# Two modulated norms of the third block made in halves of 256 tokens, with the units beside them

## The edit

The last unit ahead of each norm (`ple_last`, `w_last`) and the first unit behind it (`lora0`, `ffn_first`) are computed in two halves of 256 tokens, each half in a bank of its own. The sums, root, reciprocal, spread and the norm's tiles are made for tokens 0 to 255 and then for tokens 256 to 511, in banks 7 and 6. The sums of the first half stand on TensorE after three of the last unit's four half tiles, its spread within the fourth. The small unit `misc` (tokens' gates and a key part) moves to bank 5, the second unit of `ffn_up0` (`ffn_next`) to banks 4 and 5, and GpSimd instead of VectorE subtracts to make the low part of that unit's weights. The value tiles of the second norm lie in `qx` instead of `T`. The diff is cut to its core:

```diff
-                (f"ple_proj{l}", 1, 8), (f"ple_gate{l}", 4, 2)]
-    out += [("lora0", 1, 2), ("misc", 1, 1), ("lora1", 3, 2), ("mla_kv", 1, 8), ("mla_q0", 1, 0),
+                (f"ple_proj{l}", 1, 8)]
+        out += [(f"ple_gate{l}", 4, 2)] if l + 1 < DEPTH else [(f"ple_gate{l}", 3, 2), ("ple_last", 1, 4)]
+    out += [("lora0", 1, 4), ("misc", 1, 1), ("lora1", 3, 2), ("mla_kv", 1, 8), ("mla_q0", 1, 0),
             ("mla_q1", 1, 0), ("mla_q2", 1, 4), ("gate_mla0", 1, 2), ("gate_mla1", 3, 2), ("nsa_c", 1, 2), ("nsa_q", 2, 2),
-            ("nsa_kv", 2, 2), ("out_mla", 2, 4), ("gate_nsa0", 1, 2), ("gate_nsa1", 3, 2), ("out_nsa", 2, 4), ("w_out", 4, 2)]
+            ("nsa_kv", 2, 2), ("out_mla", 2, 4), ("gate_nsa0", 1, 2), ("gate_nsa1", 3, 2), ("out_nsa", 2, 4), ("w_out", 3, 2), ("w_last", 1, 4),
+            ("ffn_first", 1, 4), ("ffn_next", 1, 2)]
     for c, tiles in enumerate(CHUNKS_2):
-        out += [(f"ffn_up{c}", tiles, 2), (f"ffn_down{c}", 4, 2)]
+        out += [(f"ffn_up{c}", tiles - (0 if c else 2), 2), (f"ffn_down{c}", 4, 2)]
...
-            b = i % {"gate_b0": 2, "gate_b1": 2, "gate_mla1": 1, "gate_nsa1": 1}.get(name, 4)
+            b = i % {"gate_b0": 2, "gate_b1": 2, "gate_mla1": 1, "gate_nsa1": 1}.get(name, 4) + {"misc": 5, "ffn_next": 4}.get(name, 0)
...
+            n = ST["ffn_next"][0]
+            pool.wait_ge(sem("hi_made"), n + 1)
+            pool.tensor_tensor(w_lo[n % 2][:, :], raw[n % 2][:, :], w_hi[n % 2][:, :].bitcast(F32), ALU.subtract)\
+                .then_inc(sem("lo_made"), 1)
...
+            def square_half(k, half, *ready):
+
+                act.wait_ge(*ready)
+                act.wait_ge(sem("sq_added"), added + k - 2)
+                act.activation(half_of(pT[k % 2], half), half_of(h[:, k, :], half), ACT.Square)\
+                    .then_inc(sem("sq_made"), 1)
+
+            def std_half(half):
+
+                nonlocal added
+                added += 9 * half
+                act.wait_ge(*c.next("norm_summed"))
+                r = slice(2 * half, 2 * half + 2)
+                act.activation(small[:, 16 + 2 * half:18 + 2 * half], ps[7 - half][:, r], ACT.Sqrt, scale=1.0 / D,
+                               bias=C("eps")).then_inc(sem("std_made"), 1)
+
+            def high_half(half, ks, shift, value):
+                for k in ks:
+                    x_high(half_of(a_hi[:, k, :], half), half_of(value[k % 2], half), func=ACT.Identity,
+                           bias=mod[:, shift + k:shift + k + 1])
...
+            square(4, sem("ple_added"), full - 1)
             act.dma_start(wsmall[:, 0:256], cmp_w2).then_inc(sem("small_loaded"), 16)
-            norm_std()
-            norm_high(shift=0)
+            split(n + 1, g)
+            tanh_half(6, 0)
+            square(5, sem("ple_added"), full)
+            tanh_half(7, 0)
+            square_half(6, 0, sem("ple_added"), full + 1)
+            square_half(7, 0, sem("ple_added"), full + 2)
+            tanh_half(6, 1)
+            std_half(0)
+            square_half(6, 1, sem("ple_added"), full + 3)
+            high_half(0, range(4), 0, T[2:])
+            tanh_half(7, 1)
+            square_half(7, 1, sem("ple_added"), full + 4)
+            high_half(0, range(4, 7), 0, T[2:])
+            std_half(1)
+            high_half(0, (7,), 0, T[2:])
+            n, g, _, _ = ST["lora0"]
+            split(n + 1, g)
+            high_half(1, range(KT), 0, T[2:])
...
+            square_half(6, 0, *evacuated(g))
+            square_half(7, 0, *evacuated(g + 1))
+            std_half(0)
+            square_half(6, 1, *evacuated(g + 2))
+            high_half(0, range(4), 24, value)
+            square_half(7, 1, *evacuated(g + 3))
+            high_half(0, range(4, 7), 24, value)
+            std_half(1)
+            high_half(0, (7,), 24, value)
+            high_half(1, range(2), 24, value)
+            n, g, _, _ = ST["ffn_first"]
+            split(n + 1, g)
+            high_half(1, range(2, KT), 24, value)
...
+            def values_half(half, ks, gains, shift, value):
+
+                if ks[0] == 0:
+                    dve.wait_ge(*c.next("norm_spread"))
+
+                def make(k):
+                    dve.scalar_tensor_tensor(half_of(value[k % 2], half), half_of(h[:, k, :], half), gains(k),
+                                             half_of(ps[7 - half], half), ALU.mult, ALU.mult)\
+                        .then_inc(sem("value_made"), 1)
+                make(ks[0])
+                for k in ks:
+                    if k + 1 in ks:
+                        make(k + 1)
+                    dve.wait_ge(*c.next("xhi_made"))
+                    x_done(dve.scalar_tensor_tensor(half_of(a_lo[:, k, :], half), half_of(value[k % 2], half),
+                                                    mod[:, shift + k:shift + k + 1],
+                                                    half_of(a_hi[:, k, :], half).bitcast(F32), ALU.add, ALU.subtract))
...
+            def gate_half(t, half):
+                at = g + 2 * half + t - 6
+                dve.wait_ge(*tile_done(at))
+                dve.tensor_tensor(half_of(T[t % 2], half), half_of(bank(at), 0), half_of(spread, half), ALU.mult)\
+                    .then_inc(bank_free(at), 1)
+
+            def add_half(t, half):
+                v, to = half_of(T[2 + t % 2], half), half_of(h[:, t, :], half)
+                dve.wait_ge(*c.next("ple_tanh"))
+                seq(dve.scalar_tensor_tensor(v, half_of(T[t % 2], half), 1.0, half_of(proj[:, t, :], half),
+                                             ALU.add, ALU.mult))
+                dve.scalar_tensor_tensor(to, v, 0.5, to, ALU.mult, ALU.add).then_inc(sem("ple_added"), 1)
+
+            gated_add(5)
+            add_square(4)
+            split(n + 1)
+            gate_half(6, 0)
+            add_square(5)
+            gate_half(7, 0)
+            add_half(6, 0)
+            add_half(7, 0)
+            add_square_half(6, 0)
+            add_square_half(7, 0)
+            gate_half(6, 1)
+            add_half(6, 1)
+            recip_half(0)
+            values_half(0, range(4), gains, 0, T[2:])
+            gate_half(7, 1)
+            add_half(7, 1)
+            add_square_half(6, 1)
+            add_square_half(7, 1)
+            values_half(0, range(4, KT), gains, 0, T[2:])
+            recip_half(1)
+            n, g, _, _ = ST["lora0"]
+            split(n + 1)
+            values_half(1, range(KT), gains, 0, T[2:])
...
+            split(n + 1)
+            out_half(6, 0)
+            add_square(5)
+            out_half(7, 0)
+            add_square_half(6, 0)
+            add_square_half(7, 0)
+            out_half(6, 1)
+            recip_half(0)
+            values_half(0, range(4), gains, 24, value)
+            out_half(7, 1)
+            add_square_half(6, 1)
+            add_square_half(7, 1)
+            values_half(0, range(4, KT), gains, 24, value)
+            recip_half(1)
+            values_half(1, range(KT), gains, 24, value)
...
+            def half_tile(n, g, x, half, j, within=None):
+
+                at = g + 2 * half + j
+                if TURN[at] > 0:
+                    pe.wait_ge(bank_free(at), TURN[at])
+                for k in range(KT):
+                    w = weight(n, 256 * k + P * j, 256 * k + P * j + P)
+                    for p, q in ((0, 0), (0, 1), (1, 0)):
+                        ins = pe.matmul(half_of(bank(at), 0), w[p], half_of(x[q][:, k, :], half), start=k == p == q == 0,
+                                        stop=k == KT - 1 and p == 1)
+                    if k == KT - 1:
+                        ins.then_inc(sem("tile_done"), 1)
+                    if within:
+                        within(k)
+
+            def half_unit(n, g, x, half, inputs, within=None):
+
+                for j in range(2):
+                    if TURN[g + 2 * half + j] > 0:
+                        pe.wait_ge(bank_free(g + 2 * half + j), TURN[g + 2 * half + j])
+                for k in range(KT):
+                    pe.wait_ge(*inputs[k])
+                    for j in range(2):
+                        w = weight(n, 256 * k + P * j, 256 * k + P * j + P)
+                        for p, q in ((0, 0), (0, 1), (1, 0)):
+                            ins = pe.matmul(half_of(bank(g + 2 * half + j), 0), w[p], half_of(x[q][:, k, :], half),
+                                            start=k == p == q == 0, stop=k == KT - 1 and p == 1)
+                        if k == KT - 1:
+                            ins.then_inc(sem("tile_done"), 1)
+                    if within:
+                        within(k)
+
+            def halves(out_stage, in_stage, x):
+
+                n, g, _, _ = ST[out_stage]
+                ready(n)
+                half_tile(n, g, x, 0, 0)
+                half_tile(n, g, x, 0, 1)
+                half_tile(n, g, x, 1, 0)
+                norm_sums(0)
+                half_tile(n, g, x, 1, 1, lambda k: norm_spread(0) if k == 4 else None)
```

(169 more changed lines are left out.)

5 lines of the change are left out of this document (removed).

## The computation

```python
# end of blocks one and two
e = rms_norm(h, norm_ple_g[i])
h = h + jax.nn.sigmoid(e @ w_ple_gate[i]) * (p[i] @ w_ple_proj[i])
...
# third block
mod = jax.nn.silu(c) @ ada_w[l] + ada_b[l]
sh1, sc1, gt1, sh2, sc2, gt2 = [m[:, None, :] for m in jnp.split(mod, N_MOD, axis=-1)]
h = rms_norm_2(x, norm1_gain[l]) * (1.0 + sc1) + sh1
z = h @ w_in[l]
(c_q, c_kv, k_pe, q_n, k_c, v_c, k_s, v_s, k_w, v_w,
 g_nsa, g_mla_merge, g_nsa_merge) = jnp.split(z, split_at, axis=-1)
...
merged = jax.nn.sigmoid(g_mla_merge) * y_mla + jax.nn.sigmoid(g_nsa_merge) * y_nsa
x = x + gt1 * (merged @ w_out[l])
h2 = rms_norm_2(x, norm2_gain[l]) * (1.0 + sc2) + sh2
x = x + gt2 * ((jax.nn.silu(h2 @ ffn_w_gate[l]) * (h2 @ ffn_w_up[l])) @ ffn_w_down[l])
```

## The kernel as it stood

| what | value |
|---|---|
| median of 3 runs | 2618.53 us |
| the profiled execution | 2617.75 us |
| its span | 2616.0 us |
| TensorE matmul busy | 2538.1 us, 97% |
| VectorE busy | 1372.2 us, 52% |
| ScalarE busy | 926.1 us, 35% |
| GpSimd busy | 38.1 us, 1% |
| mean granted TensorE clock | 0.987 of full speed |

### One profiled run, no edit

The page is one execution under the profiler, slowest core; times in us unless marked ns, Lnnn a source line. Parts: engine busy times, 40 slices in busy tenths (PEclk is TensorE's granted clock), DMA queues, the critical chain, the costliest instruction groups (busy, mean ns, idle before and its releaser), DMA issues.

```text
span 2616.0 us, 30170 instructions
## 1 busy us (share of the span) xinstructions
PE 2538.1 (97%) x11929; PEld 2049.6 (78%) x11929; DVE 1372.2 (52%) x1935; ACT 926.1 (35%) x1336; POOL 38.1 (1%) x63
## 2 busy tenths in 40 slices
PE   8999999999999999999999999989999889899999
PEld 6778887888888877888788888868777557788887
DVE  5556356554556655645644445555553665543433
ACT  5432333332234443223332233444633453332222
POOL 5000000000000000000000000000000000000000
PEclk9999999999999999999999999989999899999999
DMA  4122223434433212222333333223122001222222
GB/s 158 65 81 84 93 97 105 168 130 145 160 130 105 93 65 81 97 82 98 106 134 129 113 128 113 97 83 110 52 97 81 18 32 65 80 97 96 96 97 97
DMA packets 38133, 258.76 MB, mean 99 GB/s; under 512 B 4225, under 2 KB 4481, under 8 KB 7681
## 3 DMA queue, kind: packets, MB, share of 16 engines
q1 hardware_dynamic: 32832, 226.92, 25.4%
q10 hardware_dynamic: 5152, 30.20, 3.3%
q0 software_dynamic: 32, 0.00, 0.0%
HBM read 255.01 MB, written 2.10 MB: 98 GB/s over the span
## 4 chain that ended last, share of the span: by engine, by line
PE 90%; DVE 6%; ACT 2%; issue 1%; DMA 0%; DVEq 0%; ACTq 0%; SPq 0%
PE ps L1788 62%; PE ps L1812 9%; PE ps L1990 5%; PE ps L1848 5%; PE ps L1934 2%; PE ps L1974 1%; PE ps L1955 1%; PE ps L2197 1%; DVE small L1174 1%; DVE w_lo L1012 1%; ACT pads L587 1%; DVE pads L1213 1%; PE ps L2030 1%; DVE ps L1172 0%; PE ps L1913 0%
## 5 line engine op out<-in xcount | busy, mean ns | idle before, releaser
L1012 DVE TENSOR_TENSOR w_lo<-raw,w_hi 128x2048 fp32r<-128x2048 f32 x209 | 479.2, 2293 | 350.4 <-ACT w_hi L507 301.6
L1788 PE MATMUL ps<-a_hi,w_hi 128*128 128x512 f32 x1416 | 553.8, 391 | 5.4 <-DVE qt L1239 1.6
L1788 PE MATMUL ps<-a_hi,w_lo 128*128 128x512 f32 x1416 | 551.1, 389 | 0.0
L1788 PE MATMUL ps<-a_lo,w_hi 128*128 128x512 f32 x1416 | 551.0, 389 | 0.0
L507 ACT ACTIVATE w_hi<-raw 128x2048 fp32r<-128x2048 f32 x199 | 379.7, 1908 | 416.5 <-PE ps L1788 352.0
L1788 PEld LDWEIGHTS ps<-a_hi,w_hi 128*128 128x128 f32 x1416 | 265.3, 187 | 64.0 <-issue 6.3
L1788 PEld LDWEIGHTS ps<-a_lo,w_hi 128*128 128x128 f32 x1416 | 265.4, 187 | 56.0 <-issue 1.0
L1788 PEld LDWEIGHTS ps<-a_hi,w_lo 128*128 128x128 f32 x1416 | 265.3, 187 | 55.9
L1788 PE MATMUL ps<-f_hi,w_hi 128*128 128x512 f32 x708 | 275.4, 389 | 0.0
L1788 PE MATMUL ps<-f_lo,w_hi 128*128 128x512 f32 x708 | 275.4, 389 | 0.0
L1788 PE MATMUL ps<-f_hi,w_lo 128*128 128x512 f32 x708 | 275.4, 389 | 0.0
(11 more groups left out here) (331 smaller groups left out, 3494.2 us busy)
## 6 DMA issues: line engine op xcount, KB each, us to landing
raw<-weights SPq DMA_DIRECT2D x209, 1024.0 KB, 4.9
ada_w<-ada ACTq DMA_DIRECT2D x24, 1024.0 KB, 4.9
h<-x_t SPq DMA_DIRECT2D x4, 512.0 KB, 6.5
merged<-cmp_w SPq DMA_DIRECT2D x2, 1024.0 KB, 6.1
out<-h SPq DMA_DIRECT2D x8, 256.0 KB, 2.0
raw<-weights SPq DMA_DIRECT2D x4, 256.0 KB, 5.3
kt<-c_row ACTq DMA_DIRECT2D x2, 512.0 KB, 3.6
pads<-p_t ACTq DMA_DIRECT2D x2, 512.0 KB, 4.0
```

The costliest lines, as they stand in the source:

```text
L1012: dve.tensor_tensor(w_lo[n % 2][:, :], raw[n % 2][:, :], w_hi[n % 2][:, :].bitcast(F32), ALU.subtract).then_inc(sem("lo_made"), 1)
L1788: ins = pe.matmul(dst, a[i], b[j], start=done == 0, stop=done == total - 1)
```

## Forecast, written ahead of the run

TensorE was taken to bound the kernel, with 29.2 us lost at two norms; less 24 us still lost and 1.4 us for halved matmuls, about 4 us gained: 2614.5 us, 8 times in 10 between 2609 and 2620.

## Measured

The kernel needs nearly the same time, 0.31% more.

The changed kernel takes 2622.23 us (median of 20 runs, 2618.25 to 2625.45) against 2613.26 us for the kernel before in the same runs (2607.78 to 2619.01). The ratio is 1.0031, 95% interval [1.0024, 1.0038]: slower by some 8 us, where 4 us less were forecast, and outside the range of 2609 to 2620 us. The ratio is estimated over all fast runs of both kernels and is not the quotient of the two medians. The kernel before took 2613.26 us in these 20 runs; the forecast had started from the 2618.53 us of its first three.

A forecast was written before the change was run, and what follows sets the result against it.

The forecast's parts named there:

- that the halves hide the first half's sums and norm under the last half tile: At both norms, the first half's sums and norm run under the last half tile; about 4 us gained overall.
- halved matmuls: In the halved units, a pair of matmuls costs 240 ns instead of 233, 1.4 us over four units.
- 16.9 us lost before: First place, gate to second unit behind the norm's small unit: 33.7 us for 1.5 units of work, 16.9 lost.
- the sum of what VectorE does: VectorE paces the rest: 0.85 to 0.95 us per half tile, plus residual, squares and, at the first place, a weight subtraction.
- 12.3 us lost before: Second place, 2240.84 to 2264.30 us: 23.5 us for one unit of work, 12.3 us lost.
- that only 14 and 10 us stay lost: After the change, an estimated 14 us stay lost at the first place and 10 us at the second.
- the 0.85 to 0.95 estimated: VectorE's time in us for each of 16 half tiles of the norm, against TensorE's 0.72 us for six matmuls.
- the new banks: Behind the small unit, new banks spare the wait for its bank; part of the about 4 us gained.
- The way to a slower kernel that was named: Shorter gaps keep TensorE's clock low, ScalarE's weight copies and table loads land between halves: 2624 us; slower had chance 0.08.

The follow-up runs named there:

- the second place alone: Changed kernel with the norm behind the gate put back as before, halves kept only at the norm behind the output product; ratio 1.0017 [1.0005, 1.0029] to the kernel before.

## Review

### Why the prediction was wrong

The forecast was 2614.5 us, 4 us faster; the change made the kernel 0.31% slower, [0.24%, 0.38%], some 8 us.

**The main cause is the placing of two weight subtractions.** With VectorE's subtraction of `lora0`'s weights moved behind the first half's reciprocal, and GpSimd's subtraction of `ffn_next`'s weights given to VectorE behind the norm's last tile, the changed kernel measured 0.9995 of the kernel before, [0.9984, 1.0006], instead of 1.0031. Each move alone took back about half: 1.0014 [1.0000, 1.0027] with the first, 1.0016 [1.0004, 1.0027] with the second. The stretch around each norm, from one trace of each kernel, as TensorE's busy time plus its waits in us:

| kernel | first norm | second norm |
|---|---|---|
| before | 44.74 + 10.78 = 55.52 | 33.25 + 6.83 = 40.08 |
| changed | 48.70 + 9.39 = 58.09 | 33.69 + 9.00 = 42.69 |
| VectorE's subtraction moved | 46.57 + 8.52 = 55.09 | 33.73 + 9.00 = 42.73 |
| GpSimd's given to VectorE | 49.43 + 8.75 = 58.18 | 32.79 + 6.35 = 39.14 |
| both | 45.75 + 9.31 = 55.06 | 34.27 + 6.36 = 40.63 |

- **The step that failed at the first place: that the halves hide the first half's sums and norm under the last half tile.** They came too late for that. The last unit's first half tile is done in 2.9 us (24 matmuls at 120 ns), but VectorE had 2.29 us of weight subtraction ahead of it in its order, for weights that TensorE read 12 us later. In the kernel before that order did no harm: a whole tile takes 5.4 us, and VectorE still stood idle for 2.3 us ahead of the last one. TensorE waited 3.14 us inside the last unit and then ran its next 25 matmuls at a granted clock of 0.50 (1.2 GHz). In all it waited less than before, 9.4 us against 10.8, but its busy time grew by 4.0 us; halved matmuls explain 1.2 us of that (an estimate: two units of 48 matmuls, each now two of 120 ns in place of one of 227), and the rest goes with the half speed behind waits of 3.1, 3.4 and 2.3 us. So the stretch grew by 2.6 us, where the estimate had it shrink by 2.2 (16.9 us lost before, 14 after, and 0.7 us for halved matmuls). With that subtraction alone moved it took 55.1 us.
- **The step that failed at the second place: the sum of what VectorE does.** It counted VectorE's tiles, residuals and squares and left out the new instruction of GpSimd, although the diff showed it and no row of the profile before had a price for it. It took 4.50 us, and VectorE's tile that started 0.28 us behind it took 4.49 us instead of 0.48. TensorE stood idle for 4.7 us and ran the next 20 matmuls at 213 ns instead of 120. The stretch grew by 2.6 us, where the estimate had it shrink by 1.6 (12.3 us lost before, 10 after, and 0.7 us for halved matmuls); with the subtraction on VectorE it took 39.1 us, although that instruction then lies at the end and TensorE waits 1.4 us for it. The Trainium skill, "SBUF — State Buffer", section "Who interferes with whom", says that a VectorE instruction with two SBUF inputs and a GpSimd instruction that reads SBUF exclude each other, and that the later one blocks until the earlier ends. The trace agrees: the held tile reads `qx` and `a_hi` from SBUF and ended 0.27 us behind GpSimd's instruction. The Trainium skill's "GPSIMD Engine Reference", section "Elementwise — side-by-side cycle accounting", gives 4497 ns for an add of two inputs of 2048 float32 elements on GpSimd and 2293 ns on VectorE; 4.50 and 2.29 us were measured here for a subtraction of that size.
- **The step that failed even without these two subtractions: that only 14 and 10 us stay lost.** With both moved the stretches took 55.1 and 40.6 us, where the estimate makes them 53.3 and 38.5 (55.5 less 2.2, 40.1 less 1.6), so nothing was gained. Before, TensorE waited in a few single pieces, mainly for the sums (5.4 and 2.2 us) and for the first tile (2.5 us at each place). With both subtractions moved it still waited for the norm's tiles, 8.4 us at the first place and 5.0 at the second. VectorE needs 0.91 us for a half tile where TensorE needs 0.72, as the forecast had it; but two single waits at the first place, of 3.4 and 3.0 us, make up most of the 8.4. Ahead of the one lie ScalarE's table load (1.28 us) and the gate's second half; ahead of the other ScalarE's copy (1.90 us) and VectorE's subtraction (2.29 us) of the small unit's weights. The forecast named this work and gave it too little time; no run moved it, so what each piece costs is not shown. The halved matmuls were priced too low as well: a pair took 240 ns, but against 227 ns for one of 512 columns (48 in 10.88 us in the kernel before), not 233, which is 2.5 us over four units and not 1.4.
- **What was right.** 256-column matmuls came at 120 ns, and a half tile of the norm took VectorE 0.91 us (the starts of successive low parts), within the 0.85 to 0.95 estimated. The waits on either side of the small unit, 1.5 us for `lora0`'s last tile and 0.8 us for the small unit's copy, are gone with the new banks, on which the forecast had counted.
- **The way to a slower kernel that was named** was a low clock through the halves, and ScalarE's weight copies and table loads between them, with 2624 us. The trace shows the low clock, and the time is near the 2622.2 measured; that is in part luck, since the two misplaced subtractions were not in it. The copies and table loads stand in the same order in the kernel that came out level, so they did not make the changed kernel slower than the one before, though they help to explain why nothing was gained. This way got a chance of 8%, too little for a schedule in which four engines run in fixed orders.

**What stays open.** The two stretches account for 5.2 of the 8 us in the one pair of traces. The attention between them, the same code in all kernels, took 474.4 us in the trace of before and 473.6 in that of the change, 474.1 and 473.8 in two of the experiments' traces and 468.4 to 468.8 in the other three; whole runs of the kernel before spread from 2607.6 to 2622.0 us, with mean granted clocks from 0.991 down to 0.985. Whether the change made the longer course of the attention more frequent, or whether the rest sits in the second stretch, was not settled. That stretch varies with TensorE's clock: with the second place alone changed it took 44.1 us and not 42.7, with the same 9.0 us of waits, at a granted clock of 0.88 instead of 0.92; with the code of before it took 38.4 us in one trace and 40.1 in another, at 0.91 and 0.87.

### What to carry to other kernels

When a stage is cut in halves, each engine's fixed order has to be cut again too: an instruction that was harmless ahead of a tile of 5.4 us stands in the way of one of 2.9 us. Ask of each long instruction when its result is read, and put it where its engine waits anyway. Work given to GpSimd to relieve VectorE is not free for VectorE: look at what VectorE reads in that time, and price the new instruction before the rest of the sum. Count TensorE's waits together with the clock behind them: 9.4 and 9.3 us of waits at the first place went with 48.7 us of busy time in the changed kernel and 45.8 with both subtractions moved.

### What the runs showed of the hardware that was not expected

- A GpSimd subtraction of 128x2048 float32 (4.50 us) held a VectorE instruction that started 0.3 us later until it was over: 4.49 us instead of 0.48, in the changed kernel and with the second place alone.
- One wait of TensorE was paid twice. In the changed kernel, behind idle times of 3.1 us (the first half's sums) and 4.7 us (the held tile), its clock was granted at 0.50 and the 256-column matmuls took 213 ns; behind the waits of 1.9 and 1.7 us in the second stretch they came at 120 ns. The length of one wait did not settle it: with both subtractions moved, ten matmuls behind a wait of 3.4 us still came at 120 ns before they fell to 213, and in the second stretch the matmuls fell to 213 ns 1.4 us behind a wait of 1.9 us.
